# Layer norms summed into all partitions, and the first four products of a feed-forward stage ordered by high and low parts

## The chip, the cores and the metric

One core of one Trainium2 chip. The metric is device time in microseconds, of a whole execution; less is better. In the profile PE is TensorE's matmuls and PEld its weight loads, DVE is VectorE, ACT ScalarE, POOL GpSimd, SP SyncE, whose queue starts the DMAs.

## What is computed

Two layers of a streaming encoder over 640 frames (512 of a prompt, 8 streams of 16 new ones) of 1024 features. Each layer is a half-step feed-forward block, a token mixer (attention) and a second half-step feed-forward block, each with a residual and a layer norm, so there are four feed-forward stages (0 to 3) and six norms (0 to 5):

```python
def layer_norm(x, g, b):
    xf = x.astype(jnp.float32)
    mu = jnp.mean(xf, axis=-1, keepdims=True)
    var = jnp.mean(jnp.square(xf - mu), axis=-1, keepdims=True)
    y = (xf - mu) * lax.rsqrt(var + LN_EPS) * g.astype(jnp.float32) + b.astype(jnp.float32)
    return y.astype(x.dtype)

def swiglu(x, wg, wu, wd):
    return (jax.nn.silu(x @ wg) * (x @ wu)) @ wd

def half_ffn_block(x, wg, wu, wd, g, b):
    return layer_norm(ALPHA * x + 0.5 * swiglu(x, wg, wu, wd), g, b)

for layer in range(DEPTH):          # DEPTH = 2
    x = half_ffn_block(x, *ffn1)
    x = layer_norm(ALPHA * x + mixer(x), ln_g[layer, 1], ln_b[layer, 1])
    x = half_ffn_block(x, *ffn2)
```

## The kernel before

Activations lie with features on the 128 partitions and the 640 frames along the free axis: `xres` holds eight tiles (`KD = 8`) of 128 x 640. Every large product is made of three matmuls in a fast 32-bit format: both operands are split into a high part (a copy rounded to that format) and a low part (the rest), and high x high, high x low and low x high are summed. ScalarE writes high parts, VectorE the low parts of feed-forward weights, GpSimd the low parts of the frames (`xbl`, `xl`) and of the other weights.

Each engine runs its own instruction list, written out by hand, with semaphores between them. There is no planner: what stands behind a waiting instruction on its engine waits too.

A feed-forward stage (`ffn`, once in each engine's list) makes gate and up projections by a scheme of seven products in place of eight for each pair of 2x2 blocks (`RING = 7`; the order of the first ones is `FIRST = (0, 5, 3, 1, 2, 4, 6)`, gate and up in turn). The first four products of a stage, numbers 0 to 3, are the blocks j = 0 and j = 5 of gate and up. They use the frames' tiles as they come out of the norm: j = 0 tiles 0 to 3, j = 5 tiles 4 to 7. Products 4 to 13 need sums of weight blocks (`sums`, four VectorE instructions of 128x512) and differences of frame blocks (`diff`, `high_diff`, `low_diff`), which VectorE and ScalarE hand to each other. A ring of seven weight buffers holds high and low parts: when product q is counted in `f_mm`, ScalarE takes its snapshot of the accumulator where there is one, makes the high part of weight q + 7 (`high`, L888) and one of the differences' high parts (L892); VectorE makes low part q + 7 (`low`, L1204) and a difference (L1215) or a difference's low part (L1219). Weights come by DMA into two halves of `raw2`; the load of the next pair is started by SyncE (L524) when VectorE's low part of product 12, the last reader of that half, is done. The eleventh product of the stage, number 10, adds onto an accumulator of which ScalarE must first have taken a snapshot (`f_snap`), and that snapshot (L910) stands in ScalarE's list behind the high part of product 14, which waits for that load.

The down projection adds into `xres` tile by tile (VectorE L1282; after the mixers L1159). With the last set of a stage the norm's statistics begin. VectorE clears two accumulators, then for each tile d adds it to `zsum` and, when ScalarE has squared it (L948, L859), adds the square to `qsum`. `statistics` on TensorE then sums over partitions: five one-column matmuls for each of `zsum`, the last tile and `qsum`, with the data as weights and a column of 1/1024 (`ones`), so that each frame's mean and mean square stand in [128, 5]. On VectorE: copy, square, subtract; on ScalarE the root (L972, behind a table load); on VectorE the reciprocal (L1319). To bring them back along the free axis in all partitions, each is multiplied onto five diagonals (`on_diagonals`, L1302) and TensorE multiplies a matrix of ones with them ("spread", L1759), into `spread_ps[0]` (mean) and `spread_ps[1]` (one over the root). Then VectorE centres (L1328) and scales (L1335) tile by tile, one tile apart, into the two buffers of `sq`, and ScalarE applies gain and bias twice, to the high part for the products (L978, L980) and to `xres` (L981). `norm` in each list holds this.

Ahead of a feed-forward stage that follows a norm directly, its first seven weights are prepared within the norm: low parts 0 to 2 before the last tile's addition, 3 and 4 and then 5 and 6 between the small instructions. The norms are followed by: 0 the first projections of mixer A, 1 stage 1, 2 stage 2, 3 the projections of mixer B, 4 stage 3, 5 the output. Ahead of the projections there is no such work on VectorE.

Of the kernel before, what the change touches and what calls it, by code (L numbers as in the profile page):

```python
# [6 lines left out]
ACT = mybir.ActivationFunctionType  # L7
# [15 lines left out]
def hybrid_encoder_step(nc, io):  # L23
# [62 lines left out]
    STEP = 8  # L86
    LOADS = 2 + (4 + KH) * (SETS - 1) + KH
# [42 lines left out]
    with ExitStack() as ctx:  # L130
# [17 lines left out]
        ones = sb("ones", [P, 1])  # L148
# [10 lines left out]
        diag = big[:, 2:4, :]  # L159
# [27 lines left out]
        mean, mean2, var, std, rstd = (sb(n, [P, TT]) for n in ("mean", "mean2", "var", "std", "rstd"))  # L187
# [71 lines left out]
        mean_copied = sem("mean_copied")  # L259
# [4 lines left out]
        diag_done = sem("diag_done")  # L264
        spread = sem("spread")
# [427 lines left out]
        def _(pool):  # L693
# [5 lines left out]
            nc.gpsimd.memset(ones[:], 1.0 / D).then_inc(s_const, 1)  # L699
            nc.gpsimd.memset(eps[:], EPS).then_inc(s_const, 1)  # L700
            nc.gpsimd.memset(one[:], 1.0).then_inc(s_const, 1)
            pool.wait_ge(s_const, 4)
# [142 lines left out]
        def _(act):  # L845
# [5 lines left out]
            def down_step(n, i, kt_next, norm):  # L851
                for s in range(2):
                    split_high(s, n + 1, kt_next)
                    square_of(n, i, s, norm)

            def square_of(n, i, s, norm):
                act.wait_ge(out_taken[s], n + 2)
                act.wait_ge(qsum_done, i * 2 + (norm * (KD + 1) + 1))
                nc.scalar.activation(sq[:, s, :], row(xres, i * 2 + s), ACT.Square).then_inc(sq_done, 1)  # L859

            def down(base, norm, f):
                with act.Fori(0, DOWN - 1) as i:
                    down_step(i + base, i, KD, norm)
                high(f, 0)
                square_of(base + DOWN - 1, DOWN - 1, 0, norm)
                high(f, 1)
                high(f, 2)
                square_of(base + DOWN - 1, DOWN - 1, 1, norm)
                for q in range(3, RING):
                    high(f, q)  # L870
# [27 lines left out]
            def ffn(f, finish):  # L898
# [39 lines left out]
                def down_step(g, d):  # L938
# [4 lines left out]
                    if g == SETS - 1:  # L943
# [3 lines left out]
                        act.wait_ge(qsum_done, L * (KD + 1) + max(d, 1))  # L947
# [12 lines left out]
            def to_ffn(f):  # L960
                def finish(d):
                    if d == KD - 3:
                        for q in range(3):
                            high(f, q)
                    if d == KD - 1:
                        for q in range(3, RING):
                            high(f, q)
                return finish
# [1041 lines left out]
```

## Time and profile before

| | us |
|---|---|
| median of 3 runs | 2749.5 (2747.15 to 2751.34) |
| the profiled execution, its own time | 2754.45 |
| its span, first to last instruction | 2752.7 |
| PE busy | 2586.0 (94%) |
| DVE busy | 1745.7 (63%) |
| ACT busy | 1184.1 (43%) |
| POOL busy | 359.7 (13%) |
| mean granted TensorE clock, share of full | 0.966 |

Busy shares are averages over all stages. The chain that ended last follows the work back from the last instruction and says which engine held it. A timeline row is one instruction or several equal ones in a row: start, the time from the first one's start to the last one's end, and in brackets how long the engine was idle before and what released it ("issue" where the view knows no releaser). Matmul times overlap: the start of the next one gives their pace. PEclk is the granted TensorE clock as a share of 2.4 GHz.

### The profile page before, as it was taken

To read this page: it belongs to the slowest core of one execution; us is meant where nothing else is said; L and a number is where in the kernel's file an instruction comes from. 1 tells how busy PE (TensorE), PEld (TensorE's weight loads), DVE (VectorE), ACT (ScalarE), POOL (GpSimd) and SP (SyncE) were. 2 spreads that over 40 slices of the span, in tenths; PEclk is the share of its full clock that TensorE was granted. 3 is DMA by queue.
4 is the path that set the end of the run, shared out by engine and by line. 5 is a ranking of instruction groups with operands and counts; after the bars stand their busy time and mean duration, and the time that the engine had idled before them with its cause. 6 is when DMAs were issued, how large, how long until landed. Compare 5 with 4: busy or idle time off the path is not lost.

```text
span 2752.7 us, 47292 instructions
## 1 busy us (share of the span) xinstructions
PE 2586.0 (94%) x17816; PEld 2423.4 (88%) x17816; DVE 1745.7 (63%) x3061; ACT 1184.1 (43%) x2273; POOL 359.7 (13%) x406
## 2 busy tenths in 40 slices
PE   6999999998888899999989999999987998999998
PEld 6999998997557799999979999987874697999997
DVE  6766667112656876666787666673855577766666
ACT  5444444323542554444465444443254525444444
POOL 4000000433312200000010000012246221000000
PEclk9999999999999899999989999999999998999998
DMA  2323322233393122222213222222130621222222
GB/s 93 107 96 111 106 82 62 71 113 110 114 314 129 58 81 85 77 90 80 77 31 97 73 85 85 82 57 49 51 93 13 152 61 62 93 62 77 85 77 62
DMA packets 260480, 241.05 MB, mean 88 GB/s; under 512 B 13777, under 2 KB 235201, under 8 KB 260289
## 3 DMA queue, kind: packets, MB, share of 16 engines
q1 hardware_dynamic: 260288, 238.47, 28.1%
q8 instruction: 123, 2.02, 0.3%
q14 instruction: 69, 0.56, 0.1%
HBM read 223.46 MB, written 14.98 MB: 87 GB/s over the span
## 4 chain that ended last, share of the span: by engine, by line
PE 81%; issue 5%; DVE 4%; ACT 4%; POOL 3%; DMA 2%; SPq 0%; DVEq 0%; POOLq 0%; ACTq 0%
PE ps L1695 37%; PE ps L1706 21%; PE ps L1626 12%; PE ps L1636 1%; PE ps L1795 1%; DMA raw<-in_ffn_w_up 1%; PE ps L1808 1%; PE ps L1785 1%; PE ps L1852 1%; POOL xbl L731 1%; PE ps L1838 1%; PE ps L1868 1%; PE ps L1759 1%; PE ps L1889 1%; ACT wh L888 1%
## 5 line engine op out<-in xcount | busy, mean ns | idle before, releaser
L1695 PE MATMUL ps<-xbh,wh 128*128 128x320 f32 x1392 | 432.5, 311 | 21.5 <-issue 21.5
L1695 PE MATMUL ps<-xbl,wh 128*128 128x320 f32 x1392 | 431.8, 310 | 0.0
L1695 PE MATMUL ps<-xbh,wl 128*128 128x320 f32 x1392 | 431.2, 310 | 0.0
L1695 PE MATMUL ps<-xbl,whx 128*128 128x320 f32 x1008 | 311.7, 309 | 0.0
L1695 PE MATMUL ps<-xbh,whx 128*128 128x320 f32 x1008 | 311.6, 309 | 0.0
L1695 PE MATMUL ps<-xbh,wlx 128*128 128x320 f32 x1008 | 311.5, 309 | 0.0
L1282 DVE SCALAR_TENSOR_TENSOR xres<-xres,ps 128x640 f32<-128x640 f32 x192 | 157.5, 820 | 233.6 <-PE ps L1706 233.6
L708 POOL TENSOR_TENSOR wl<-raw,wh 128x1024 fp32r<-128x1024 f32 x56 | 141.1, 2521 | 1162.2 <-ACT wh L849 1162.2
L1695 PEld LDWEIGHTS ps<-xbh,wh 128*128 128x128 f32 x1392 | 264.5, 190 | 22.5 <-issue 22.5
L1695 PEld LDWEIGHTS ps<-xbl,wh 128*128 128x128 f32 x1392 | 264.3, 190 | 0.0
L1695 PEld LDWEIGHTS ps<-xbh,wl 128*128 128x128 f32 x1392 | 264.1, 190 | 0.0
L888 ACT ACTIVATE wh<-s_buf 128x512 fp32r<-128x512 f32 x224 | 140.5, 627 | 171.5 <-PE ps L1706 139.7
L888 ACT ACTIVATE whx<-raw 128x512 fp32r<-128x512 f32 (+1 forms) x228 | 139.3, 613 | 165.4 <-PE ps L1706 86.3
L1204 DVE TENSOR_TENSOR wl<-raw,wh 128x512 fp32r<-128x512 f32 (+1 forms) x228 | 153.6, 674 | 86.8 <-ACT wh L888 76.1
L888 ACT ACTIVATE wh<-raw 128x512 fp32r<-128x512 f32 (+1 forms) x228 | 139.6, 614 | 149.7 <-PE ps L1706 101.9
L1204 DVE TENSOR_TENSOR wlx<-raw,whx 128x512 fp32r<-128x512 f32 (+1 forms) x228 | 154.1, 679 | 75.5 <-ACT whx L888 74.2
L1706 PE MATMUL ps<-hh,wh 128*128 128x320 f32 x800 | 183.8, 310 | 13.1 <-DVE xres L1282 7.4
L1695 PEld LDWEIGHTS ps<-xbh,wlx 128*128 128x128 f32 x1008 | 189.6, 188 | 0.0
L1695 PEld LDWEIGHTS ps<-xbl,whx 128*128 128x128 f32 x1008 | 189.2, 188 | 0.0
L1695 PEld LDWEIGHTS ps<-xbh,whx 128*128 128x128 f32 x1008 | 189.2, 188 | 0.0
L1626 PE MATMUL ps<-xh,wh 128*128 128x320 f32 x800 | 183.0, 310 | 2.5 <-POOL wl L708 2.0
L1706 PE MATMUL ps<-hl,wh 128*128 128x320 f32 x800 | 183.0, 309 | 0.0
(296 smaller groups left out, 5616.3 us busy)
## 6 DMA issues: line engine op xcount, KB each, us to landing
raw<-in_ffn_w_gate SPq DMA_DIRECT2D x44, 1024.0 KB, 5.4
raw<-in_ffn_w_up SPq DMA_DIRECT2D x44, 1024.0 KB, 5.4
raw<-in_ffn_w_down SPq DMA_DIRECT2D x80, 512.0 KB, 3.5
a_kc<-in_cache_a_k SPq DMA_DIRECT2D x16, 1024.0 KB, 5.4
a_vc<-in_cache_a_v SPq DMA_DIRECT2D x16, 1024.0 KB, 5.2
raw<-in_a_w_in SPq DMA_DIRECT2D x24, 512.0 KB, 3.8
raw<-in_b_w_in SPq DMA_DIRECT2D x16, 512.0 KB, 3.8
skewed<-tab SPq DMA_DIRECT2D x16, 328.0 KB, 6.0
```

The costliest lines, as they stand in the source:

```text
L708: nc.gpsimd.tensor_tensor(wl[s][:, 0:kt, :], raw[s][:, 0:kt, :], wh[s][:, 0:kt, :].bitcast(F32), ALU.subtract).then_inc(w_lo[s], 1)
L731: nc.gpsimd.tensor_tensor(x_block(xbl, k), x_res(k), x_block(xbh, k).bitcast(F32), ALU.subtract).then_inc(xl_ready, 1)
L888: nc.scalar.activation(high_of(q)[:, 0:tiles_of(q), :], weights_of(q), ACT.Copy).then_inc(f_hi, 1)
L1204: nc.vector.tensor_tensor(low_of(q)[:, 0:k, :], weights_of(q), high_of(q)[:, 0:k, :].bitcast(F32), ALU.subtract).then_inc(f_lo, 1)
L1282: nc.vector.scalar_tensor_tensor(out=two(z), in0=two(z), scalar=ALPHA if g == 0 else 1.0, in1=ps[:, b:b + 2, 0:TH], op0=ALU.mult, op1=ALU. ...
L1626: mm = nc.tensor.matmul(ps[:, 2 * s + c, 0:TH], w[:, k, :], x[:, k, TH * c:TH * (c + 1)], start=k == 0 and j == 0, stop=k == kt - 1 and j ...
L1636: mm = nc.tensor.matmul(ps[:, 2 * s + c, 0:TH], w[:, k, :], x[:, k, TH * c:TH * (c + 1)], start=k == 0 and w is wh[s] and x is xh, stop=la ...
L1695: mm = nc.tensor.matmul(ps[:, bank, 0:TH], w[:, k, :], xb[:, x, k, :], start=starts and k == 0 and i == 0, stop=k == KH - 1 and i == 2, sk ...
L1706: mm = nc.tensor.matmul(ps[:, b + c, 0:TH], w[:, k, :], x[:, k, TH * c:TH * (c + 1)], start=k == 0 and i == 0, stop=k == tiles - 1 and i == 2)
L1759: mm = nc.tensor.matmul(spread_ps[i][:, lo:hi], one[:], diag[:, i, lo:hi], start=True, stop=True)
L1785: nc.tensor.matmul(ps[:, 2 * (u % 2) + r, 0:P * (qt + 1)], mix["qT"][rows, t, P * qt:P * (qt + 1)], keys, start=True, stop=True).then_inc( ...
L1795: mm = nc.tensor.transpose(ps[:, 4 + r, P * k:P * (k + 1)], prob_buf(m, u, r)[:, P * k:P * (k + 1)], ident[:])
```

## The change

**Statistics.** The matrix `one` is now filled with 1/1024 and `ones` is gone. TensorE multiplies it with `zsum`, `qsum`, the last tile and the last tile's square, 640 columns each in fp32, so that mean and mean square stand at once in all partitions in `spread_ps[0]` and `spread_ps[1]`. The diagonals and the spreads are gone. The mean's square (now on ScalarE), the variance, the root and the reciprocal become 128x640 instructions; the reciprocal is written over `spread_ps[1]`. VectorE centres tile 0 ahead of the variance, tiles 1 and 2 ahead of the reciprocal, and from then on stays three tiles ahead of the scaling.

**Sums.** The accumulators are no longer cleared: the first addition takes tiles 0 and 1 directly. The last tile and its square are added by TensorE. So there are six additions to each accumulator (`NSUM = 6`).

**Look-ahead.** Ahead of a stage that follows a norm, five low parts (0 to 4) stand before the last tile's addition and two behind it; in stage 1 the sums of weight blocks for stage 2 move from tiles 3 and 4 to tiles 1 and 2 and the low parts are spread over tiles 4 to 6. The hardware loops of `down` on VectorE and ScalarE are written out.

**First four products.** All matmuls with the frames' high parts (two for each tile and product) of the four products come first, then those with their low parts. Each product is counted after its own last low part.

```diff
             def norm(L, last=False, split=None):
-                dve.wait_ge(mean_done, L + 1)
-                nc.vector.tensor_copy(mean[:], ps[:, 6, 0:TT]).then_inc(mean_copied, 1)
-                dve.wait_ge(mean_copied, L + 1)
-                nc.vector.tensor_tensor(mean2[:], mean[:], mean[:], ALU.mult).then_inc(m2_done, 1)
-                on_diagonals(0, mean)
-                if split:
-                    low(split, 3)
-                    low(split, 4)
...
-                nc.vector.reciprocal(rstd[:], std[:]).then_inc(rstd_done, 1)
-                dve.wait_ge(rstd_done, L + 1)
-                on_diagonals(1, rstd)
+                def centre(k):
+                    nc.vector.tensor_tensor(xres[:, k, :], xres[:, k, :], spread_ps[0], ALU.subtract).then_inc(centred, 1)
+
                 if split:
                     low(split, 5)
                     low(split, 6)
...
+                dve.wait_ge(m2_done, L + 1)
+                centre(0)
+                dve.wait_ge(msq_done, L + 1)
+                nc.vector.tensor_tensor(var, spread_ps[1], m2, ALU.subtract).then_inc(var_done, 1)
+                for k in range(1, 3):
+                    centre(k)
+                dve.wait_ge(std_done, L + 1)
+                nc.vector.reciprocal(spread_ps[1], std).then_inc(rstd_done, 1)
+                dve.wait_ge(rstd_done, L + 1)
+                for k in range(KD):
+                    if k + 3 < KD:
+                        centre(k + 3)
+                    dve.wait_ge(centred, L * KD + k + 1)
+                    if k >= 2:
+                        dve.wait_ge(x_ready, (L + 1) * KD + k - 1)
+                    nc.vector.tensor_tensor(sq[:, k % 2, :], xres[:, k, :], spread_ps[1], ALU.mult).then_inc(scaled, 1)
```

```diff
             def norm(L, last=False, split=False):        # ScalarE
+                act.wait_ge(mean_done, L + 1)
+                nc.scalar.activation(m2, spread_ps[0], ACT.Square).then_inc(m2_done, 1)
                 act.wait_ge(var_done, L + 1)
-                nc.scalar.activation(std[:], var[:], ACT.Sqrt, bias=eps[:, 0:1]).then_inc(std_done, 1)
+                nc.scalar.activation(std, var, ACT.Sqrt, bias=eps[:, 0:1]).then_inc(std_done, 1)
```

```diff
             def statistics(L, taken, count):             # TensorE
-                def sums(bank, of, first, last):
-                    for j in range(TT):
-                        mm = nc.tensor.matmul(ps[:, bank, j:j + 1], of[:, P * j:P * (j + 1)], ones[:, 0:1],
-                                              start=first and j == 0, stop=last and j == TT - 1)
+                def sums(i, of, first):
+                    for lo, hi in ((0, 512), (512, T)):
+                        mm = nc.tensor.matmul(spread_ps[i][:, lo:hi], one[:], of[:, lo:hi], start=first, stop=not first)
                     return mm
-                pe.wait_ge(zsum_done, (L + 1) * KD)
-                sums(6, zsum, True, False)
+                pe.wait_ge(zsum_done, NSUM * (L + 1))
+                sums(0, zsum, True)
+                pe.wait_ge(qsum_done, NSUM * (L + 1))
+                sums(1, qsum, True)
                 pe.wait_ge(taken, count)
-                sums(6, xres[:, KD - 1, :], False, True).then_inc(mean_done, 1)
-                pe.wait_ge(qsum_done, (L + 1) * (KD + 1))
-                sums(7, qsum, True, True).then_inc(msq_done, 1)
-                for i in range(2):
...
-                    mm.then_inc(spread, 1)
+                sums(0, xres[:, KD - 1, :], False).then_inc(mean_done, 1)
+                pe.wait_ge(sq_done, KD * (L + 1))
+                sums(1, sq[:, 1, :], False).then_inc(msq_done, 1)
```

```diff
                     if dp == 0 and j in (0, 5):          # TensorE, pair_step
...
-                        for k in range(KH):
-                            pe.wait_ge(xl_ready, k0 + k + 1)
-                            mm = nc.tensor.matmul(ps[:, bank, 0:TH], wh_[:, k, :], xbl[:, x, k, :], start=False,
-                                                  stop=k == KH - 1)
...
+                        if j == 5 and kind:
+                            for e in (0, 5):
+                                for m in range(2):
+                                    low_products(m, e).then_inc(f_mm, 1)
+                        return
...
+                def low_products(kind, j):
+                    for k in range(KH):
+                        pe.wait_ge(xl_ready, base + (KH if j == 5 else 0) + k + 1)
+                        mm = nc.tensor.matmul(acc(kind, 2 if j == 5 else 0), high_of(op_pair(kind, 0, j))[:, k, :],
+                                              xbl[:, X_OF[j], k, :], start=False, stop=k == KH - 1)
+                    return mm
```

```diff
                         if i == DOWN - 1:                # VectorE, down: ahead of tiles 6 and 7
+                            sums(f, s, 0)
+                            if s:
+                                for q in range(5):
+                                    low(f, q)
...
-                        if f == 1 and d in (3, 4):       # VectorE, ffn
-                            sums(f + 1, d - 3, 0)
-                        if f == 1 and d == KD - 2:
-                            for q in range(3):
+                        if f == 1 and d in (1, 2):
+                            sums(f + 1, d - 1, 0)
+                        if f == 1:
+                            for q in {4: (0,), 5: (1, 2), 6: (3, 4)}.get(d, ()):
                                 low(f + 1, q)
```

## Rows read from the trace of the kernel before

**Rows 1.** The page, the chain that ended last, share of the span by engine

```profile
PE 81%; issue 5%; DVE 4%; ACT 4%; POOL 3%; DMA 2%; SPq 0%; DVEq 0%; POOLq 0%; ACTq 0%
```

**Rows 2.** Timeline of PE around norm 1: start us, us, instructions, idle before

```profile
917.61 1.17 PE L1745 MATMUL ps<-ones,big 128*128 128x1 f32 x10
...
928.50 0.60 PE L1686 MATMUL ps<-xbh,whx 128*128 128x320 f32 x1 [1.76 <-ACT xbh L978]
...
937.19 1.27 PE L1690 MATMUL ps<-xbl,whx 128*128 128x320 f32 x4
...
943.38 0.42 PE L1690 MATMUL ps<-xbl,whx 128*128 128x320 f32 x1 [1.53 <-POOL xbl L731]
...
944.81 0.75 PE L1690 MATMUL ps<-xbl,wh 128*128 128x320 f32 x4
```

**Rows 3.** Timeline of DVE around norm 1

```profile
915.81 1.89 DVE L1204 TENSOR_TENSOR wlx<-raw,whx 128x512 fp32r<-128x512 f32 x3
917.81 0.82 DVE L1159 SCALAR_TENSOR_TENSOR xres<-xres,ps 128x640 f32<-128x640 f32 x1
...
925.30 1.55 DVE L1328 TENSOR_TENSOR xres<-xres,ps 128x640 f32<-128x640 f32 x2
```

**Rows 4.** Timeline of ACT around norm 1

```profile
918.67 0.74 ACT L859 ACTIVATE big<-xres 128x640 f32<-128x640 f32 x1 [4.36 <-DVE xres L1159]
...
927.70 0.65 ACT L978 ACTIVATE xbh<-big,b_t,g_t 128x320 fp32r<-128x320 f32 x1 [4.61 <-DVE big L1335]
...
939.25 0.91 ACT L981 ACTIVATE xres<-big,b_t,g_t 128x640 f32<-128x640 f32 x1
```

**Rows 5.** Timelines around norm 0 (PE, ACT) and norm 2 (DVE, ACT)

```profile
466.80 1.17 PE L1745 MATMUL ps<-ones,big 128*128 128x1 f32 x10
...
478.33 0.92 ACT L980 ACTIVATE xh<-big,b_t,g_t 128x640 fp32r<-128x640 f32 x1 [5.24 <-DVE big L1335]
...
1354.67 0.82 DVE L1282 SCALAR_TENSOR_TENSOR xres<-xres,ps 128x640 f32<-128x640 f32 x1 [0.77 <-PE ps L1706]
...
1380.01 0.81 DVE L1282 SCALAR_TENSOR_TENSOR xres<-xres,ps 128x640 f32<-128x640 f32 x1
...
1390.18 0.65 ACT L978 ACTIVATE xbh<-big,b_t,g_t 128x320 fp32r<-128x320 f32 x1 [4.73 <-DVE big L1335]
```

**Rows 6.** Timelines of stage 1's first products (DVE, SP's queue, PE)

```profile
942.19 2.49 DVE L1219 TENSOR_TENSOR xbl<-tt,xbh 128x1280 fp32r<-128x1280 f32 x1 [0.27 <-ACT xbh L892]
...
955.38 0.37 SPq L524 DMA_DIRECT2D raw<-in_ffn_w_gate  x1
...
962.01 0.61 PE L1695 MATMUL ps<-xbh,wh 128*128 128x320 f32 x1 [5.90 <-issue]
```

**Rows 7.** Timelines around norm 5 (PE, ACT)

```profile
2725.48 1.17 PE L1745 MATMUL ps<-ones,big 128*128 128x1 f32 x10
...
2729.37 1.47 PE L1759 MATMUL ps<-big,one 128*128 128x512 f32 x4
...
2734.72 0.92 ACT L981 ACTIVATE xres<-big,b_t,g_t 128x640 f32<-128x640 f32 x1 [4.60 <-DVE big L1335]
```

**Rows 8.** Groups by line and form of VectorE's reciprocals: xcount, busy us, mean ns, idle

```profile
L1391 DVE RECIPROCAL at_inv<-at_sum 128x2 f32<-128x2 f32 x64 | 10.3, 160 | 1.6 <-ACT nat L1025 0.7 <-ACT work L1025 0.7 <-ACT big L1025 0.2
...
L1450 DVE RECIPROCAL rinv<-rsum 128x1 f32<-128x1 f32 x32 | 5.3, 164 | 33.0 <-ACT big L1013 33.0
...
L1319 DVE RECIPROCAL rstd<-std 128x5 f32<-128x5 f32 x6 | 1.1, 191 | 2.6 <-ACT std L972 2.6
```

**Rows 9.** Two windows: PE, PEld, DVE, ACT, POOL busy; PEclk, DMA share, GB/s

```profile
917.90:921.30 3.40, 3.05 (x27) 2.96 (x27) 2.56 (x6) 2.63 (x5) 0.00 (x0) 1.00 0.01 2
921.40:938.40 17.00, 13.29 (x35) 9.06 (x35) 15.81 (x24) 12.37 (x17) 6.39 (x6) 0.50 0.00 0
```

**Rows 10.** Timelines of stage 0's first products (PE, ACT)

```profile
30.36 0.36 PE L1686 MATMUL ps<-xbh,whx 128*128 128x320 f32 x1
...
30.60 0.44 ACT L906 ACTIVATE big<-ps 128x320 f32<-128x320 f32 x1 [3.66 <-PE ps L1690]
```

More of the change, by code:

```diff
@@ L1151, in slopes @@
                 nc.vector.tensor_copy(nslope_s[:], ps[:, 5, 0:2]).then_inc(s_const, 1)
-            def down_step(n, i, first, norm, final=False, between=None):
-                for s in range(2):
-                    if s and between:
-                        between()
-                    z = row(xres, i * 2 + s)
-                    dve.wait_ge(mm_done[s], n + 2)
-                    nc.vector.scalar_tensor_tensor(out=two(z), in0=two(z), scalar=ALPHA if first else 1.0,
-                                                   in1=out2(s), op0=ALU.mult, op1=ALU.add).then_inc(out_taken[s], 1)
-                    if not (final and s == 1):
-                        dve.wait_ge(out_taken[s], n + 2)
-                        dve.wait_ge(zsum_done, i * 2 + (norm * KD + s + 1))
-                        nc.vector.tensor_tensor(zsum, zsum, z, ALU.add).then_inc(zsum_done, 1)
-                    dve.wait_ge(sq_done, i * 2 + (norm * KD + s + 1))
-                    dve.wait_ge(qsum_done, i * 2 + (norm * (KD + 1) + s + 1))
-                    nc.vector.tensor_tensor(qsum, qsum, sq[:, s, :], ALU.add).then_inc(qsum_done, 1)
@@ L1169, in clear_sums, with add_stats @@
[L1169 to L1183 removed]
+            def add_stats(L, d, taken, count):
+                if d < KD - 1:
+                    dve.wait_ge(taken, count)
+                    if d:
+                        if d > 1:
+                            dve.wait_ge(zsum_done, NSUM * L + d - 1)
+                        nc.vector.tensor_tensor(zsum, xres[:, 0, :] if d == 1 else zsum, xres[:, d, :],
+                                                ALU.add).then_inc(zsum_done, 1)
+                        dve.wait_ge(sq_done, L * KD + d + 1)
+                        if d > 1:
+                            dve.wait_ge(qsum_done, NSUM * L + d - 1)
+                        nc.vector.tensor_tensor(qsum, sq[:, 0, :] if d == 1 else qsum, sq[:, d % 2, :],
+                                                ALU.add).then_inc(qsum_done, 1)
@@ L1285, in down_step @@
                     if g == SETS - 1:
[L1286 to L1296 removed]
+                        add_stats(L, d, f_dn, n + 1)
+                        if f == 1 and d in (1, 2):
+                            sums(f + 1, d - 1, 0)
+                        if f == 1:
+                            for q in {4: (0,), 5: (1, 2), 6: (3, 4)}.get(d, ()):
                                 low(f + 1, q)
```

133 lines of the change are left out of this document (44 added, 89 removed).

## Prediction

> **What bounds the kernel now.** First I read the page's chain that ended last: TensorE holds 81% of it, VectorE and ScalarE 4% each [rows 1]. So a change pays only where TensorE waits, and costs wherever it makes TensorE wait longer. Next I read the timelines where TensorE is idle. They are the six norms and one place in each feed-forward stage. At norm 1 its last product ends at 917.61, where the sums begin, and the first product of the next stage starts at 928.50 [rows 2]. In those 10.9 us the work runs in a ring: VectorE's last addition, ScalarE's square, the sums, the small mean and variance instructions, two spreads, the first scaled tile, ScalarE's first output at 927.70 [rows 2, 3, 4]. Norm 4 repeats it to 0.01 us. Norm 0, and norm 3 which repeats it, need 11.5 us from the last product to ScalarE's first output; there is no look-ahead work on VectorE there [rows 5]. The eight outputs behind it are ScalarE's, until 940.16 [rows 4].
>
> The other place is the eleventh product of each feed-forward stage: 5.90 us idle [rows 6]. The view names no releaser; the code does. That product waits for a ScalarE snapshot standing behind a high-part copy that waits for a DMA issued at 955.38. The DMA waits for VectorE's twelfth-ahead low part, at the end of a relay between ScalarE and VectorE (high part, low part, difference). The relay begins when TensorE counts the first product done. So TensorE's time in the first products only matters through that count.
>
> **The statistics.** Removed: 30 one-column passes, the copy, two small products, two diagonals and the late spread. Added: eight 640-column fp32 sums per norm (four instructions on each side of the last addition), a 640-wide square, subtraction, root and reciprocal. The price of one 640-column sum is a spread: 1.47 us at full clock, which holds some 0.4 us of filling; four in a row should take 1.07 each [rows 7]. At half clock the same work would take 2.13.
>
> Norm 1, step by step. VectorE now makes five low parts, not three, ahead of the last addition. Three took 1.89, so five take 3.1: from 915.81 to 918.9, and the addition starts at 918.93 instead of 917.81 [rows 3]. That is 1.1 late. TensorE meanwhile sums zsum and qsum, 917.61 to 919.75: covered exactly. The addition ends at 919.75, so the third sum runs to 920.8, the square (0.74) ends at 920.5, and the fourth sum runs to 921.9; with 0.25 until they are seen, the mean is there at 921.1 and the second moment at 922.15. ScalarE has two high parts after its square, to 921.6, then squares the mean to 922.3. VectorE centres tile 0 (0.73 each back to back [rows 3]), subtracts for the variance to 923.95, centres tiles 1 and 2 to 925.4. ScalarE loads its table under that and takes the root (a value between the square's 0.74 and the affine form's 0.91 [rows 4]), 924.0 to 924.85: hidden by the centring. Then the reciprocal.
>
> **The reciprocal decides.** No row shows a wide one. Small ones: 164 ns for one element a partition, 160 for two, 191 for five [rows 8]. The lines through one and five, and two and five, rise by 6.75 and 10.3 ns an element; the best line through all three by 7.6. A two-operand instruction takes 0.82 for 640, so about 1.05 an element with its fixed part. Bounds for 640 elements: 0.82 below, if the rise is only the fixed part wandering, and 6.7 above. 4.5 is the shallow slope. I take 7.6 ns, so 0.15 + 4.85 = 5.0 us, because 27 to 31 ns over three or four elements is several times what the other width would allow. The Trainium skill, "VectorE: DVE Perf Modes", section "First, the fixed hardware budget", says the reciprocal iterates its divide with a repeat count of eight. By that, as an estimate, eight passes per element give about 5.5 us and the whole change some 3 us more; the small rows agree in direction, no row shows the wide case.
>
> So in norm 1 the reciprocal runs 925.35 to 930.35, then one centring is issued ahead of the first scaling, which ends at 931.9; ScalarE's first output starts at 931.95 against 927.70 [rows 4]: 4.25 late. With 0.82 in place of 5.0 it would be 0.05 late. After that nothing is won: centring and scaling alternate at 1.47 a tile and ScalarE needs 1.38 to 1.62 a tile, as now, so the last output ends 4.25 later too. Tiles centred ahead do not help a stage that ScalarE paces.
>
> Norm 2 starts better. Its last addition waits today until 1380.01, behind VectorE's own work. The new order lets VectorE begin with the second tile as soon as it is there, 12 matmuls after the first (1354.67 + 1.8 = 1356.4 [rows 5]), and then never wait: six tiles of three 0.8 us instructions (14.5), eight 512-wide weight sums and five low parts at 0.60 to 0.62 (8.0) put the addition at 1378.9. First output 1391.95 against 1390.18: 1.8 late. Norms 0 and 3: no low parts; mean 3.45 after the last product (466.80), second moment 4.5, variance 472.65, reciprocal from 474.1, first output 480.7 against 478.33 [rows 5]: 2.4 late. The slow diagonal there goes away, and that is in this number. TensorE also starts the following pair after a longer rest; I add 0.5, an estimate, for some 1 us more at half rate, so 2.9. Norm 5: last product 2725.48, by the same steps first output 2739.3 against 2734.72 [rows 7]: 4.6 late; the stores behind it only move.
>
> **The order of the first four products.** All 32 high-part matmuls now precede the 16 with low parts, and the first product is counted only after its four low-part matmuls at the end. Matmuls start every 0.147 at full clock and 0.267 at half (0.75 and 1.27 for four, less the last one's own 0.31 and 0.47 [rows 2]). What it gains: behind the last low part (943.38) come five matmuls instead of thirteen, 8 x 0.147 = 1.2 us. But that gain ends in the 5.90 us wait. What it costs: the ScalarE relay starts today as soon as its last output ends, because product one was counted long before. Now the last output's high part is seen 0.8 before the norm's end, then nine or ten high-part matmuls and four low ones follow. The granted clock is 1.00 until 921.3 and 0.50, the 1.2 GHz level, from 921.4 to 938.4 [rows 9], after a stretch in which TensorE ran only narrow sums and spreads; it comes back after solid work. With a pause of ten us and gaps between tiles I expect 0.50 through this stage. So product one is counted at last output + 3.2. At 1.00 it would be 1.6 after it, some 4 us less over three stages; that is an end of the range. (The Trainium skill, "TensorE: Matmul & The Clock Gate", section "Why this matters for your kernels", warns of idle gaps between bursts of matmuls, since they bring the low clock; by that, the count comes at 3.2, and the trace agrees.) Against the delay, VectorE's first low difference takes 2.49 today because GpSimd is still working; later it should take the 1.5 of two 640-wide halves [rows 3, 6]: minus 1.0. Net 2.2 per stage after a norm. In the first feed-forward stage nothing is awaited: the first product ends at 30.36 and ScalarE begins at 30.60. With 32 high parts first (12 matmuls are done by then, 20 more and four low ones at 0.147 follow) ScalarE begins at 34.0 [rows 10]. That is 3.4.
>
> **Sum.** Stage 0: 3.4. Norm 0: 2.9. Norm 1 and stage 1: 4.25 + 2.2 = 6.45. Norm 2 and stage 2: 1.8 + 2.2 = 4.0. Norm 3: 2.9. Norm 4 and stage 3: 6.45. Norm 5: 4.6. Together 30.7 us. The profiled span is 2752.7 and its own run 2754.45, so 1.75 lie around it; that run is 5 above the median 2749.5. I add to each: span 2783.4, its run 2785, median 2780.2, called 2780. The unrolled loops and the removed clears lie under TensorE's work and count nothing; if that cover went, two clears would cost 1.3 a norm.
>
> **Rivals.** (A) The reciprocal is an ordinary width: 0.82, so 6 x 4.2 = 25 less: 5 us over, 2755. That ends on the other side: within 0.2% (5.5 us, about what a measurement of this kernel can tell from no change), so not slower. For it: 0.82 is the price of every other 640-wide form. Against it: the 191. It decides below about 0.9 us. Chance 0.12. (B) The reorder keeps what it saves: the relay does not set the eleventh product, so each stage gains 1.2 instead of losing 2.2 (three times) or 3.4: 30.7 - 10.0 - 4.8 = 16 over, 2765. For it: the view names no releaser for that wait. Against it: the same wait stands in all four stages, at the same product. Chance 0.15. (C) The wide sums run at 0.50 of the clock: the second moment comes 3.3 later six times, 2800. For it: the fall at 921.4. Against it: 1.00 through the sums now, and 1.47 in norm 5. Chance 0.04. Forecast 0.66, and 0.03 for things outside these.
>
> **Numbers.** Predicted 2780. The reciprocal's slopes give -3 to +10, the clock in the first products -4, the reorder -15. The likeliest case alone holds 2770 to 2791; to reach 8 in 10 I take in B: 2763 to 2791. Left out are A, C and what lies outside the cases. That is 0.19 left out. Of A's 0.12, some 0.02 is faster, 0.07 within 0.2%, 0.03 slower; of what lies outside the cases 0.02 is faster. Chances: faster 0.04, within 0.2% 0.07, slower 0.89.
>
> **What would show it.** The reciprocal's row, 5.0 against 0.82. ScalarE's first output 14.3 after the last product in norms 1 and 4, 13.9 in norms 0 and 3. The last addition 1.3 after the last product in norms 1, 2 and 4. The eleventh product still waiting, with its load issued later; the first snapshot of each stage waiting for TensorE. Wrong would be: a reciprocal under 1 us; a wait before the eleventh product that shrinks by what the reorder saves; a clock of 0.50 under the wide sums.

## The result and the profile after

| | before | after |
|---|---|---|
| median, us | 2748.5 (2747.15 to 2751.34, 4 runs) | 2770.27 (2767.82 to 2774.26, 4 runs) |
| profiled execution, its own time | 2754.45 | 2769.3 |
| its span | 2752.7 | 2767.6 |
| mean granted clock, share of full | 0.966 | 0.965 |

The ratio is 1.0079, with a 95% interval of 1.0065 to 1.0092: 21.8 us slower, where 30.7 were predicted. Between the two profiled executions lie only 14.9, because that of before was 5 to 6 above its median and that of after 1 below.

Norm 1 in the timelines of the changed kernel. TensorE's rows (they answer to [rows 2]): the sums, then the first product of the next stage.

```profile
920.15 2.32 PE L1723 MATMUL ps<-big,one 128*128 128x512 f32 x8
922.31 1.25 PE L1723 MATMUL ps<-xres,one 128*128 128x512 f32 x4
923.39 1.25 PE L1723 MATMUL ps<-big,one 128*128 128x512 f32 x4
934.09 0.61 PE L1657 MATMUL ps<-xbh,whx 128*128 128x320 f32 x1 [9.45 <-ACT xbh L973]
```

VectorE's rows, against [rows 3]: the last addition, the variance, two centrings, the reciprocal, the first scaled tile.

```profile
921.24 0.81 DVE L1173 SCALAR_TENSOR_TENSOR xres<-xres,ps 128x640 f32<-128x640 f32 x1
...
925.32 0.82 DVE L1295 TENSOR_TENSOR big<-ps,big 128x640 f32<-128x640 f32 x1
926.05 1.54 DVE L1287 TENSOR_TENSOR xres<-xres,ps 128x640 f32<-128x640 f32 x2
927.51 4.15 DVE L1299 RECIPROCAL ps<-big 128x640 f32<-128x640 f32 x1
931.70 0.82 DVE L1287 TENSOR_TENSOR xres<-xres,ps 128x640 f32<-128x640 f32 x1
932.44 0.81 DVE L1307 TENSOR_TENSOR big<-xres,ps 128x640 f32<-128x640 f32 x1
```

ScalarE's rows, against [rows 4]: mean squared, table load, root, first output, last output, and behind it the first snapshot of stage 1.

```profile
923.77 0.68 ACT L965 ACTIVATE big<-ps 128x640 f32<-128x640 f32 x1
924.47 1.28 ACT L967 ACT_TABLE_LOAD   x1
926.17 0.83 ACT L967 ACTIVATE big<-big,eps 128x640 f32<-128x640 f32 x1 [0.42 <-DVE big L1295]
933.29 0.65 ACT L973 ACTIVATE xbh<-big,b_t,g_t 128x320 fp32r<-128x320 f32 x1 [6.29 <-DVE big L1307]
...
944.84 0.91 ACT L976 ACTIVATE xres<-big,b_t,g_t 128x640 f32<-128x640 f32 x1
948.86 0.44 ACT L902 ACTIVATE big<-ps 128x320 f32<-128x320 f32 x1 [3.11 <-PE ps L1674]
```

The sums, the square, the table load and the root pass as the steps had them. From 927.51 to 931.66 VectorE does nothing but the reciprocal; these 4.15 us are the larger part of the 6.29 that ScalarE idles before its first output, and centring and scaling are the rest of it. The groups by line and form give all six:

```profile
L1299 DVE RECIPROCAL ps<-big 128x640 f32<-128x640 f32 x6 | 24.9, 4153 | 0.0
```

The windows (PE, PEld, DVE, ACT, POOL busy; PEclk) show the sums at full clock, and the fall behind them, later than in [rows 9]:

```profile
920.20:924.60 4.40, 4.40 (x17) 2.33 (x15) 3.08 (x6) 2.49 (x5) 0.00 (x0) 1.00 0.00 0
928.00:941.40 13.40, 5.69 (x17) 4.52 (x18) 12.31 (x13) 8.11 (x11) 3.85 (x5) 0.50 0.00 0
```

The other place is the eleventh product. First stage 0's first snapshot (against 30.60 in [rows 10]) and its eleventh product, then for stage 1 SyncE's load and the eleventh product (against [rows 6]), from the timelines of ACT, PE and SP:

```profile
33.98 0.44 ACT L902 ACTIVATE big<-ps 128x320 f32<-128x320 f32 x1 [7.07 <-PE ps L1674]
54.88 0.61 PE L1666 MATMUL ps<-xbh,wh 128*128 128x320 f32 x1 [8.28 <-ACT big L906]
...
963.23 0.37 SPq L521 DMA_DIRECT2D raw<-in_ffn_w_gate  x1
...
969.46 0.60 PE L1666 MATMUL ps<-xbh,wh 128*128 128x320 f32 x1 [8.18 <-ACT big L906]
```

The longer wait now carries a name, the snapshot of L906. The page's group holds it for all four stages; the same group of before idled 21.5 us:

```profile
L1666 PE MATMUL ps<-xbh,wh 128*128 128x320 f32 x1392 | 433.4, 311 | 32.1 <-ACT big L906 32.1
```

**Where the time went.** I measure two stretches in each trace, both read as above: from a norm's last product to ScalarE's first output, and from the end of its last output to the eleventh product (in stage 0: the eleventh product's start, as there is no norm ahead).

| stretch | before | predicted | after |
|---|---|---|---|
| norm 0, last product to first output | 11.53 | 13.9 | 12.95 |
| norm 1 | 10.09 | 14.3 | 13.14 |
| norm 2 | 12.26 | 14.0 | 13.15 |
| norm 3 | 11.54 | 13.9 | 12.88 |
| norm 4 | 10.09 | 14.3 | 13.19 |
| norm 5 | 9.24 | 13.8 | 12.88 |
| stage 0, start of the eleventh product | 52.16 | 55.6 | 54.88 |
| stage 1, last output's end to the eleventh product | 21.85 | 24.05 | 23.71 |
| stage 2 | 21.61 | 23.8 | 23.00 |
| stage 3 | 21.71 | 23.9 | 24.19 |

The norms give 13.4 us, the eleventh products 2.7 + 1.9 + 1.4 + 2.5 = 8.5. Together 21.9, where the medians differ by 21.8. The two profiled executions differ by less, for in the stretches that the change doesn't touch (the mixers, the stages behind the eleventh product) that of before was slower by some 7 us; such stretches scatter by several us between all the traces below. So the agreement to 0.1 is closer than one pair of traces can give, and partly chance; the two halves are tested by themselves in experiments 1 and 2.

### The profile page after: what moved, and what is told of

Read it like the earlier page. It is cut to its first block, busy times and chain, and to the rows that moved or that the text cites. A ratio compares the mean times of both kernels' runs of the same rounds, so it can differ in the third digit from the quotient of the medians.

```text
span 2767.6 us, 46865 instructions
## 1 busy us (share of the span) xinstructions
PE 2560.5 (93%) x17684; PEld 2399.8 (87%) x17684; DVE 1735.3 (63%) x3007; ACT 1189.4 (43%) x2279; POOL 350.5 (13%) x405
## 4 chain that ended last, share of the span: by engine, by line
PE 80%; DVE 5%; ACT 5%; issue 4%; DMA 3%; POOL 2%; SPq 0%; ACTq 0%; DVEq 0%; POOLq 0%
PE ps L1666 37%; PE ps L1684 21%; PE ps L1597 12%; PE ps L1607 2%; PE ps L1767 1%; PE ps L1780 1%; DMA raw<-in_ffn_w_up 1%; PE ps L1810 1%; PE ps L1757 1%; DVE ps L1299 1%; ACT xres L976 1%; DMA raw<-in_ffn_w_gate 1%; DVE xres L1287 1%; ACT xbh L973 1%; PE ps L1824 1%
## 5 line engine op out<-in xcount | busy, mean ns | idle before, releaser
L1597 PE MATMUL ps<-xl,wh 128*128 128x320 f32 x800 | 182.1, 309 | 0.0
```

Of the source, the lines that this page charges most:

```text
L1597: mm = nc.tensor.matmul(ps[:, 2 * s + c, 0:TH], w[:, k, :], x[:, k, TH * c:TH * (c + 1)], start=k == 0 and j == 0, stop=k == kt - 1 and j ...
```

## The experiments

Each was timed beside the kernel before, 5 to 12 executions of each; ratios are to it, with 95% intervals, and its median was 2749.8 to 2751.5 there. Products are counted from one here, as in the prediction; `q` in the code counts from zero, and the "products 0 and 5" of one expectation are the blocks j = 0 and j = 5, the stage's first four products.

**1 and 2: each half of the change alone.** Norms only:

```diff
-                        if j == 5 and kind:
-                            for e in (0, 5):
-                                for m in range(2):
-                                    low_products(m, e).then_inc(f_mm, 1)
-                        return
-                    for k in range(KH):
...
+                        for k in range(KH):
+                            pe.wait_ge(xl_ready, k0 + k + 1)
+                            mm = nc.tensor.matmul(ps[:, bank, 0:TH], wh_[:, k, :], xbl[:, x, k, :], start=False,
+                                                  stop=k == KH - 1)
+                    else:
+                        for k in range(KH):
...
```

> The changed kernel with the products of a feed-forward stage issued in the order of before; only the norms (and the lows split ahead of their last addition) are changed. Reference times: before 2748.5, after 2770.3. Theory 1 (the norms carry nearly all of the loss: by the marks of the two traces +1.4, +3.1, +0.9, +1.3, +3.1 and +3.7 us from the last product to the last output of norms 0 to 5, sum 13.5; the new product order costs a few us more): 2762 to 2768. Rival 1 (the new product order is a gain that hides part of the norms' loss): 2773 to 2778. Rival 2 (the new product order is the main loss, because it delays the count of product 1): under 2758.

Measured 2763.18 (2760.27 to 2765.16), ratio 1.0047 (1.0035 to 1.0059). The norms take what they take in the changed kernel (12.96, 13.14, 13.15, 12.88, 13.21, 12.88), and the eleventh products start 21.68, 21.73 and 21.73 behind the norm's last output, as before. The time is the theory's, and 12.9 us by the ratio fit the 13.4 of the norms.

The order only is the same edit reversed, put into the kernel before.

> The kernel before with the new product order alone: of products 0 and 5 of gate and up, all matmuls with high parts go ahead of those with low parts. Theory 1 (product 1 of the stage is counted later, the vector and the scalar engine run their lists later, and product 11 waits longer for its snapshot; what the order saves at the norm is swallowed there): product 11 of stage 0 starts near 54.9 instead of 52.2 us, and the kernel takes 2750 to 2757. Rival 1 (a gain of about 1.2 us, eight matmuls, in each stage with a norm ahead): 2743 to 2746. Rival 2 (all of the loss): 2765 or more.

Measured 2765.22 (2757.68 to 2771.28), ratio 1.0050 (1.0033 to 1.0067): more than my theory's 2750 to 2757, and at the edge of the second rival's 2765. The eleventh product starts at 55.23 in stage 0, and 24.30, 23.65 and 24.36 behind the norms: 10.2 us later in sum than before. The norms' first outputs are within 0.1 of before but for norm 5, 0.7 later. The first rival, a gain, is out; the second, that the order is all of the loss, is refuted by experiment 1, where the norms alone cost 0.47%. The group's idle time is 33.0 where before had 21.5 and norms only 18.1:

```profile
L1695 PE MATMUL ps<-xbh,wh 128*128 128x320 f32 x1392 | 432.3, 311 | 33.0 <-ACT big L910 33.0
```

So both halves cost, each about half. The ratios' excesses add to 0.0097 against 0.0079 for both, within the intervals.

**3 and 4: the reciprocal.**

```diff
-nc.vector.reciprocal(spread_ps[1], std).then_inc(rstd_done, 1)
+nc.vector.tensor_scalar(spread_ps[1], std, 0.0, 1.0, ALU.mult, ALU.add).then_inc(rstd_done, 1)
```

> The changed kernel in which the reciprocal of 128x640 on the vector engine is left out: a multiply by 0 and addition of 1 of the same size stands in its place, so that the norms are only centred and not scaled by the deviation. Theory 1 (the wide reciprocal, 4.15 us six times, is on the path that sets the norm's end): the stand-in takes 0.7 to 1.1 us, each norm ends 3.1 to 3.4 us earlier, 18 to 21 us in all: 2749 to 2752. Rival (the reciprocal lies mostly beside other work, and the wide sums at four passes and the wider root cost the time): less than 8 us of gain, 2762 or more.

Measured 2753.98 (2751.43 to 2757.86), ratio 1.0011 (1.0002 to 1.0019). The stand-in took 0.82 (group by line and form), and norm 1's first output came 9.80 behind the last product, not 13.14: 3.34 less, just what the instruction is shorter.

```profile
L1299 DVE TENSOR_SCALAR ps<-big 128x640 f32<-128x640 f32 x6 | 4.9, 819 | 0.0
```

Six times 3.33 is 20; the ratio fell by 0.0068, 18.7 us. The other norms' first outputs come 3.33 to 3.34 earlier too. So all that the reciprocal takes above 0.82 lies on the path. With an instruction of 0.82 in its place (this kernel leaves the scaling by the deviation out) the wide norms save 0.2 to 0.3 us in norms 1 and 4 and 1.9 to 2.4 us in norms 0, 2 and 3 (9.61, 9.82 and 9.55 against 11.53, 12.26 and 11.54), and lose 0.3 in norm 5.

```diff
-nc.scalar.activation(std, var, ACT.Sqrt, bias=eps[:, 0:1]).then_inc(std_done, 1)
+nc.scalar.activation(std, var, ACT.Ln, bias=eps[:, 0:1]).then_inc(rstd_done, 1)
+act.wait_ge(rstd_done, L + 1)
+nc.scalar.activation(spread_ps[1], std, ACT.Exp, scale=-0.5).then_inc(std_done, 1)
...
-nc.vector.reciprocal(spread_ps[1], std).then_inc(rstd_done, 1)
-dve.wait_ge(rstd_done, L + 1)
```

> The changed kernel with root and reciprocal replaced by two operations of the scalar engine: the logarithm of variance plus epsilon, then the exponential of minus one half of it. Theory 1: 0.83 us for the root and 4.15 for the reciprocal become two operations of about 0.85 us: 3.3 us less at each norm if the function tables are loaded under other work, 20 us in all, 2750; if the exponential brings a table load of 1.28 us on the path, 12 us, 2758. Rival (the reciprocal is not on the path): no gain, or slower by the table loads, 2770 to 2778.

Measured 2756.84 (2753.59 to 2760.71), ratio 1.0023 (1.0012 to 1.0033). ScalarE's timeline at norm 1:

```profile
921.20 1.28 ACT L967 ACT_TABLE_LOAD   x1
922.90 0.83 ACT L967 ACTIVATE big<-big,eps 128x640 f32<-128x640 f32 x1 [0.42 <-DVE big L1297]
923.75 1.28 ACT L969 ACT_TABLE_LOAD   x1
925.04 0.71 ACT L969 ACTIVATE ps<-big 128x640 f32<-128x640 f32 x1
927.37 0.65 ACT L975 ACTIVATE xbh<-big,b_t,g_t 128x320 fp32r<-128x320 f32 x1 [1.62 <-DVE big L1307]
```

The first table load is hidden by the variance, the second is not: it can start only when the logarithm has left. First output 10.50 behind the last product; 2.64 won six times is 15.8, and the ratio fell by 0.0056, 15.4 us. It is the expectation's case with the second load on the path.

**5: the first products counted early.** In the kernel before, against experiment 2:

```diff
-                        if j == 5 and kind:
-                            for e in (0, 5):
-                                for m in range(2):
-                                    low_products(m, e).then_inc(f_mm, 1)
+                        if j == 0:
+                            low_products(kind, 0).then_inc(f_mm, 1)
+                        elif kind:
+                            for m in range(2):
+                                low_products(m, 5).then_inc(f_mm, 1)
...
```

> The kernel before with half of the new order: the high parts of product 5 of gate and up still go ahead of their low parts, but the low parts of product 0 stand right behind its high parts, so that products 1 and 2 of the stage are counted as early as in the kernel before. Edit alone took 13.7 us more with the full new order. Theory (the late count of products 1 and 2 starts the lists of the scalar and vector engines late, these split the weights late, the load of the next gate tile is issued late, and product 11 waits for it): product 11 of stage 0 starts near 52.2 us as before and not at 55.2, and the kernel takes 2746 to 2753. Rival (it is the order of the matmuls on the tensor engine, or the late count of products 3 and 4, that costs): 2758 or more, product 11 near 55.

Measured 2753.09 (2745.66 to 2756.21), ratio 1.0008 (0.9998 to 1.0017). The eleventh product starts at 51.73 in stage 0 and 21.71, 21.68 and 21.69 behind the norms. So of the order's 10.2 us nothing is left: it was the late count of the first two products, as the theory had it. What the half order saves ahead of products three and four isn't seen in the time either.

**6, 7, 8: the split that waits for a load.** On ScalarE, in the kernel before, in the one with the new order, and with experiment 4's norms and the old order:

```diff
-                    high(f, q + RING)
+                    if q not in (7, 8, 9, 10, 11):
+                        high(f, q + RING)
+                    if q == 11:
+                        for late in range(7, 12):
+                            high(f, late + RING)
```

> The kernel before, in which the scalar engine splits the weights of products 15 to 19 only behind the snapshots of products 8 to 12, so that no snapshot stands behind a split that waits for a load. Theory (product 11 waits for a snapshot of 0.42 us that stands behind the split of the weights of product 15, which waits for the load issued at 45.43 us): the idle time of 5.75 us ahead of product 11 falls under 2 us in all four stages, 16 to 22 us less, 2728 to 2735; if the splits held back then come late for products 15 and on, half of it comes back, 2740. Rival (the tensor engine waits there for something else, the profile names the cause 'issue'): idle time as before, 2748 or more.

> The same held-back splits with the new product order (norms as before). Theory (the order costs 13.7 us only because it moves the load that product 11 waits for; eight matmuls less of idle time at the norm remain as a gain): within 3 us of the run of the held-back splits alone, or up to 4 us faster. Rival (the order costs by itself, whatever the wait): 10 us or more above that run.

> The three findings together: the wide norms with logarithm and exponential in place of root and reciprocal, the product order of before, and the splits held back behind the snapshots. Sum: the norms-only kernel 2763.2, less 2.6 us six times (first output 10.5 us behind the norm's last product instead of 13.1) is 2747.6, less 16 to 22 us for the snapshots: 2726 to 2732. Rival (splits held back do not shorten the stages): 2746 to 2750.

Measured: 2741.06 (2737.15 to 2742.8), ratio 0.9968 (0.9957 to 0.9979); 2755.74 (2751.73 to 2761.81), ratio 1.0021 (1.0010 to 1.0032); 2735.67 (2733.18 to 2738.97), ratio 0.9947 (0.9933 to 0.9960). The first is 8.8 us under before, half of the 16 to 22; the expectation had named this case, 2740, if the held-back splits come late. They do: the eleventh product starts 2.9 to 3.2 us earlier in each stage (in stage 0 counted from the stage's first product), 12.3 in sum, but the fifteenth product now waits 1.45 us in each stage for a snapshot that stands behind the held-back splits and a table load, 5.8 in sum. The second fell to the rival: 14.7 us above the first, where my theory allowed 3. The third lies between its theory's 2726 to 2732 and its rival's 2746 to 2750: the norms' gain, and the same half of the other. The last high part of a difference and the eleventh product of stage 0 in the timelines, experiment 6:

```profile
46.54 1.27 ACT L892 ACTIVATE xbh<-tt 128x1280 fp32r<-128x1280 f32 x1 [2.38 <-DVE tt L1219]
48.57 0.53 PE L1699 MATMUL ps<-xbh,wh 128*128 128x320 f32 x1 [1.90 <-issue]
```

and experiment 7:

```profile
50.95 1.27 ACT L892 ACTIVATE xbh<-tt 128x1280 fp32r<-128x1280 f32 x1 [2.21 <-DVE tt L1219]
52.98 0.61 PE L1699 MATMUL ps<-xbh,wh 128*128 128x320 f32 x1 [5.40 <-ACT big L910]
```

The load no longer stands ahead of the snapshot in either (that of experiment 6 is issued at 45.10, ScalarE takes the snapshots at 48.04). What stands there is the fourth difference: ScalarE's high part, 46.54 to 47.81 with the old order and 50.95 to 52.22 with the new one. It waits for VectorE's difference, that for the low part before it, and so on back to ScalarE's first snapshot at 30.14 and 34.95. So the relay itself is the limit, and the load was only the last 2.9 to 3.2 us of the wait. The prediction had named both; my expectation of experiment 7 put the weight on the wrong one. (The 3.6 us in the next expectation are read from the starts alone, 52.16 against 48.57; the stage itself began 0.46 earlier in experiment 6.)

**9, 10, 11: the fourth difference taken later**, with experiment 4's norms and the held-back splits, and the old order, the new one, or the half order of experiment 5:

```diff
 ScalarE
-                    if q in (0, 2, 4, 6):
-                        high_diff(f, q // 2)
+                    if q in (0, 2, 4, 8):
+                        high_diff(f, min(q // 2, 3))
 VectorE
+                    if q == 7:
+                        low_diff(f, 3)
                     next_operand(q)
-                    if q in (0, 2, 4, 6):
+                    if q in (0, 2, 4):
                         low_diff(f, q // 2)
```

> The last kernel (logarithm and exponential, the order of before, snapshots ahead of the late splits; 2735.7) with the fourth difference of the frames moved: the scalar engine takes its high part behind the snapshot of product 9 instead of ahead of that of product 8. The second finding on the wait ahead of product 11 is that it hangs on the relay of the two engines through the four differences, which begins with the count of product 1, and on the load only in its last 3.6 us: with the splits held back it still idled 2.46 to 2.71 us with the order of before and 5.40 with the new one. Theory (relay): that idle time goes, 2.5 us in each of four stages, 2725 to 2730. Rival (the wait only moves to product 13, which needs the fourth difference): 2733 to 2738.

> As the run of the fourth difference taken late, but with the full new order of the first four products. Theory (relay): product 1 is counted 3.4 to 4.8 us later, with the fourth difference out of the way the third one's low part is ready about 1.5 us behind product 10's end and the fourth one's about as late for product 13, so 1 to 3 us a stage stay against at most 1.2 gained: 0 to 8 us above the run with the order of before. Rival (with the snapshot free the order is a gain): 3 to 5 us below it. Rival (the order costs by itself, whatever the relay): 12 us or more above it.

> As the run of the fourth difference taken late, but with the half order: products 1 and 2 whole and first, then the high parts of products 3 and 4 ahead of their low parts. With the order of before the tensor engine waits 1.17 and 1.53 us for low parts of the frames behind a norm (stages 1 to 3). Theory: the half order hides the second of these waits and counts product 1 as early: 1 to 5 us below the run with the order of before. Rival (products 3 and 4 counted 1.2 us later delay the relay by as much): within 1 us of it, or above.

Measured: 2736.35 (2730.98 to 2737.84), ratio 0.9941 (0.9927 to 0.9955); 2745.77 (2737.28 to 2751.81), ratio 0.9979 (0.9966 to 0.9991); 2736.76 (2731.43 to 2739.14), ratio 0.9946 (0.9933 to 0.9960). Experiment 9's time is not to be told from experiment 8's and lies in its rival's range. The eleventh product no longer waits (10.6 us of idle time in the four stages of experiment 8). A later one does, longer than in experiment 8: not the thirteenth, as the rival had it, but the fifteenth, in stage 0 2.92 us where experiment 8 shows 1.45. In experiment 9's timelines of ACT and PE:

```profile
51.20 0.63 ACT L884 ACTIVATE whx<-raw 128x512 fp32r<-128x512 f32 x1 [0.26 <-DMA raw<-in_ffn_w_gate]
55.02 1.28 ACT L912 ACT_TABLE_LOAD   x1
56.31 0.44 ACT L912 ACTIVATE big<-ps 128x320 f32<-128x320 f32 x1
56.90 0.38 PE L1672 MATMUL ps<-xbh,whx 128*128 128x320 f32 x1 [2.92 <-ACT big L912]
```

Between the first and the second of these rows ScalarE makes the other held-back high parts, so the snapshot (L912) that the fifteenth product waits for is held up by them and by the table load, in this run as in experiments 6 and 8. In stage 2 the product waits 1.45 us for a weight's low part instead. All four waits are 8.8 us in experiment 9 and 5.8 in experiment 8; that is 3.0 of the 10.6 back. The fifteenth product itself still starts 7.5 us earlier in sum, and the stretches from it to the norm's last product are 5.5 us longer in the trace; why, the runs don't show.

The new order costs 9.4 us there too, a little more than the theory's 0 to 8, and less than the 14.7 with the fourth difference in its old place. The half order gains nothing over the old one, as its rival had it.

**12: the relay's first links ahead of the count.** In the changed kernel:

```diff
 ScalarE, ahead of the stage's list
+                high_diff(f, 0)
 VectorE, ahead of the stage's list
                 diff(f, base, 0)
+                low_diff(f, 0)
+                diff(f, base, 1)
```

(and the same three no longer behind the counts of the first and second product).

> The changed kernel (2770.3) with one edit: the high and the low part of the first difference, and the second difference, are taken ahead of the wait for product 1 and not behind it, so that the relay of the two engines does not begin with product 1's count. Theory (relay): the second high part of a difference starts about 3 us earlier in stage 0, product 11 starts near 52 instead of 54.9 there and 1.5 to 2.5 us earlier in the other stages, 7 to 11 us in all: 2759 to 2763, the norms-only kernel's time. Rival (the new order costs through something else than the relay's start, since with the splits held back it still cost 14.7): product 11 as late as before, 2767 or more.

Measured 2764.13 (2758.4 to 2769.04), ratio 1.0042 (1.0030 to 1.0054): norms only had 1.0047. Order and norms are those of the changed kernel, and the first product is counted as late (first snapshot at 33.81 in stage 0), yet the eleventh product starts at 51.88, and 21.57, 21.82 and 21.43 behind the norms: 0.2 above before in stage 2, 0.3 under it elsewhere. That is 9.1 us less than in the changed kernel; the ratios give 10, the two medians 6.1, so that 2764.13 lies a little above the theory's 2759 to 2763 and below the rival's 2767. ScalarE's timeline behind norm 1 shows the difference's high part ahead of the first snapshot:

```profile
942.39 1.26 ACT L888 ACTIVATE xbh<-tt 128x1280 fp32r<-128x1280 f32 x1
945.49 0.44 ACT L902 ACTIVATE big<-ps 128x320 f32<-128x320 f32 x1 [1.84 <-PE ps L1677]
```

## Why the prediction was right, and where it was off

Slower was right, and so was the mechanism in both places; 2770.3 lies in the range, and A, B and C did not come. But it lies at the very low end of the likeliest case (2770 to 2791), and that it lies inside it is in part luck: the terms named for it, -3 for the reciprocal and -4 for the clock, lead from 2780 to 2773, not to the 2770 written down, and nothing in the prediction gives the other 3. By the steps:

- **The reciprocal, 5.0 us: the mis-sized term.** It took 4.15, six times 0.85 less: 5.1 of the 8.9 us by which the medians' difference was overshot. Of the three slopes of [rows 8] the shallow one, 6.75 ns an element, with the same fixed 0.15, gives 4.47 and comes nearest; what the row shows is (4.15 - 0.15) / 640 = 6.25 ns. The rest of the overshoot is 1.0 that I added for the clock (below), 1.5 in the order, and about 1.2 of small waits in the norms. Rival A's 0.82 is what the centring and scaling of the same width took, and with it in the reciprocal's place experiment 3 measured 2754, A's 2755. The Trainium skill ("VectorE: DVE Perf Modes", section "First, the fixed hardware budget") gives the reciprocal's divide a repeat count of eight, and the estimate from it was 5.5. The measured row decides: 6.25 ns is about six times the 1.05 of an ordinary instruction, not eight.
- **The other steps of norm 1** hold: addition 1.09 behind the last product (1.32 predicted), sums in one piece at 1.00 of the clock (so not C), mean squared in 0.68, root in 0.83, table load hidden, then 1.47 a tile on VectorE. Beside the reciprocal 0.35 was too much, mostly in the addition and the waits between engines.
- **Norms 0 and 3**: first output 12.95 and 12.88 against 13.9; that is the reciprocal. The 0.5 that I added for the clock isn't in the rows: the following pair's first product starts 1.07 behind the first output, as before.
- **Norm 2**: addition 1.05 behind the last product (1.0 predicted), first output 13.15 against 14.0, again the reciprocal.
- **The relay's start**, predicted 3.2 behind the norm's last output (norm 1) and at 34.0 in stage 0: 3.11 and 33.98. The low clock came for most of these products, not for all as forecast: 0.50 from 927.9 to 941.5 and from 945.0 to 948.4, but 0.99 between. It had fallen within the 9.45 us that TensorE idled before the first of them. The Trainium skill ("TensorE: Matmul & The Clock Gate", section "Why this matters for your kernels") warns that idle gaps between bursts of matmuls bring the low clock, and this trace agrees.
- **VectorE's first low difference** took 1.49, not the 2.49 of [rows 6], as predicted.
- **The cost of the order**, 10.0 in four stages: 8.5 in the changed kernel and 10.2 alone at the eleventh product. Experiments 5 and 12 show the cause from two sides: count the first product early, or let the relay not wait for it, and the cost is gone. The load, which the prediction put at the end of the relay, is its last 2.9 to 3.2 us only (experiment 6). Rival B is refuted by experiment 2.
- **From profile to median**: I scaled from before's own execution and took 5 us off. That was sound for medians (21.8 against 21.9 in the table of stretches), while the two executions differ by 14.9.

What stays open: experiment 2's median is 3.5 us more than its eleventh products explain; its interval holds both values. In experiment 7, 10.6 of the 14.7 us stand at the eleventh products, and the rest was not followed. In experiment 9 the 7.5 us won up to the fifteenth products are not in the time. Why the mixers' spans scatter (402.4 us from norm 3's last output to norm 4's last product in before, 401.7 after, 406.9 in experiment 12, the same code there in the last two) was not tried.

The versions of experiments 8, 9 and 11 beat both kernels, by 0.5 to 0.6% against before. Experiment 8 has the fewest edits.

## What to carry to other kernels

Moving a statistic from a narrow to a wide layout multiplies each later instruction's elements; ask for each of them alone what an element costs, since one operation (here the reciprocal, 4.15 us against 0.82) can cost five times its neighbours and sit on the path. An order on TensorE that finishes the same work earlier can still be slower, if other engines begin their lists at the count of its first product: ask what hangs on each count, not only when the last matmul ends. And a wait's last link (a load) need not be its limit; take it away and look at what stands there next, before expecting the whole wait back, and at what the moved work now stands ahead of.

## What the runs showed of the hardware

- VectorE's fp32 reciprocal of 128x640 took 4.15 us (six of six in the changed kernel), against 0.82 for the centring subtraction, the scaling multiplication and, in experiment 3, a two-scalar form of the same size.
- Logarithm, then exponential, of 128x640 on ScalarE took 0.83 and 0.71 us in experiment 4, with a table load of 1.28 ahead of each: with the second one on the path still 2.64 us less from last product to first output than with root and reciprocal.
- One fp32 sum of 640 columns, four matmul records in the view, took 1.25 us at a granted clock of 1.00, and two in a row 2.32: 1.07 to 1.08 us for each further one, as the prediction had read from the spreads of [rows 7].
